# Output among the output gates, three residual buffers, an earlier merge and the first head's weights first: a hybrid decoder block on eight cores

### What does this kernel compute?

```python
def hybrid_layer(x, ...):                       # x (16, 2048, 1024) float32, one layer
    xn = rms_norm(x, g_pre)
    proj = einsum("bsd,de->bse", xn, w_in)      # r_x r_z m_x m_z m_o m_i m_f gate_r gate_m
    u = causal_dwconv(r_x, rg_conv_w, rg_conv_b)                    # 4 taps
    h_r = rg_lru(u, headwise(u, rg_w_a) + rg_b_a, headwise(u, rg_w_x) + rg_b_x, rg_lambda)
    y_r = h_r * silu(r_z)
    c = silu(causal_dwconv(m_x, ml_conv_w, ml_conv_b))
    q, k, v = heads(c @ w_q), heads(c @ w_k) / 16, heads(m_x @ w_v) # 4 heads of 256
    h_m = mlstm_chunkwise(q, k, v, m_i + b_i, log_sigmoid(m_f + b_f))   # chunks of 128
    h_m = head_norm(sigmoid(m_o) * h_m) * ml_norm_g + ml_skip * c
    y_m = h_m * silu(m_z)
    y = sigmoid(gate_r) * (y_r @ w_branch_r) + sigmoid(gate_m) * (y_m @ w_branch_m)
    return x + rms_norm(y @ w_out, g_post)
```

### Which lines change?

It has five parts. The four output steps of a tile each come one gap earlier in the last period of the next tile. The first two merge steps of a tile (GM and GR of block 0) move from the next tile's first period to the last two gaps of the tile's own last period, in all tiles but the last; the merge's other steps move up. The residual rows use three buffers in place of two; the third one is the buffer of the norm's rows, whose load for the first 128 rows of a tile comes later in the step list. The five small transfers are each split into the first head's part, put in front of or among the first weights, and the other heads' part, put after all of them; two semaphores replace five. The product of q and k weights (QW) of heads 1 to 3 moves from the middle of its period to the end of the period before it.

```diff
@@ -105,9 +105,9 @@
     gaps = [[] for _ in range(10)]
     if t > 0:
         merge = [(k, t - 1, d, 0) for d in range(KC) for k in ("GM", "GR", "BM", "BR")]
-        counts = ((1, 0, 1, 1, 1, 2, 1, 1, 1, 1), (1, 1, 1, 1, 1, 1, 1, 1, 1, 1),
-                  (1, 1, 1, 1, 1, 1, 1, 1, 1, 0), (0, 1, 1, 1, 0, 0, 0, 0, 0, 0))
-        done = sum(sum(c) for c in counts[:h])
+        counts = ((0, 1, 1, 1, 1, 1, 1, 1, 1, 1), (1, 1, 1, 1, 1, 1, 1, 1, 1, 1),
+                  (1, 1, 1, 1, 1, 1, 1, 1, 1, 0), (0, 1, 1, 0, 0, 0, 0, 0, 0, 0))
+        done = 2 + sum(sum(c) for c in counts[:h])
         for gap, n in zip(gaps, counts[h]):
             for _ in range(n):
                 gap.append(merge[done])
@@ -133,8 +133,12 @@
     if h == 3 and t > 0:
         p = t - 1
         for s in range(NSUB):
-            gaps[5 + s] += [("WO", p, s, 0), ("WO", p, s, 1), ("WM", p, s, 0)]
-            gaps[6 + s] += [("WY", p, s, 0)]
+            gaps[4 + s] += [("WO", p, s, 0), ("WO", p, s, 1), ("WM", p, s, 0)]
+            gaps[5 + s] += [("WY", p, s, 0)]
+    if h == 3 and t < NT - 1:
+
+        gaps[8] += [("GM", t, 0, 0)]
+        gaps[9] += [("GR", t, 0, 0)]
     return gaps
 
 
@@ -164,7 +168,7 @@
         yield ("RB", *prev, 1)
     yield ("CV", t, h, 0)
     yield ("CV", t, h, 1)
-    if t == 0:
+    if not prev:
         yield ("QW", t, h, 0)
     if prev:
         yield ("ET", *prev, 0)
@@ -213,6 +217,8 @@
         yield from gaps[5 + s]
     yield ("L2", t, h, 3)
     yield from gaps[9]
+    if t == 0 and h < 3:
+        yield ("QW", t, h + 1, 0)
 
 
 def steps(NT):
@@ -389,15 +395,14 @@
         return es.enter_context(nc.semaphore(name))
 
 
-    ld_const, ld_wif, ld_wa, ld_wx, ld_wq, ld_wk, ld_wv = [
-        sem(n) for n in ("ld_const", "ld_wif", "ld_wa", "ld_wx", "ld_wq", "ld_wk", "ld_wv")]
+    ld_const, ld_wif, ld_head0, ld_heads = [sem(n) for n in ("ld_const", "ld_wif", "ld_head0", "ld_heads")]
     ld_ring = [sem("ld_ring%d" % i) for i in range(NRING)]
     st_ring = [sem("st_ring%d" % i) for i in range(NRING)]
     ld_cast = [sem("ld_cast%d" % i) for i in range(NRING)]
     ld_gpost = sem("ld_gpost")
     ld_x = [sem("ld_x0"), sem("ld_x1"), sem("ld_x2"), sem("ld_x3")]
-    ld_res = [sem("ld_res0"), sem("ld_res1")]
-    st_out = [sem("st_out0"), sem("st_out1")]
+    ld_res = [sem("ld_res0"), sem("ld_res1"), sem("ld_res2")]
+    st_out = [sem("st_out0"), sem("st_out1"), sem("st_out2")]
 
     pe_xT, pe_if, pe_gt, pe_rx, pe_ru, pe_rg, pe_rz = [
         sem(n) for n in ("pe_xT", "pe_if", "pe_gt", "pe_rx", "pe_ru", "pe_rg", "pe_rz")]
@@ -561,6 +566,12 @@
             return (xt[:, k, :] if k < 3 else obuf[:]), ld_x[k], 16
         return xt[:, 0, :], ld_x[0], 16 * (k - 2)
 
+    def res_rows(k):
+
+
+        t, s = divmod(k, 4)
+        return ((1, 2 * t), (2, t), (0, t), (1, 2 * t + 1))[s]
+
     def yr_slot(t, c):
         return (KC * t + c) % NYR
 
@@ -638,8 +649,8 @@
                 proj(empty_bank("mz", n), st, t, i, s, xn).then_inc(pe_mz, 1)
             elif st == "QW":
 
-                q.wait_ge(ld_wq, 16)
-                q.wait_ge(ld_wk, 16)
+                q.wait_ge(ld_head0, 80)
+                q.wait_ge(ld_heads, 80 if i > 0 else 0)
                 for e in range(2):
                     b = empty_bank("qw", 2 * g + e)
                     for kc in range(2):
@@ -664,7 +675,6 @@
                                                   cbf[:, kc, s2 * 128:(s2 + 1) * 128], ident[:]))
                 inst.then_inc(pe_kb, 1)
             elif st == "VV":
-                q.wait_ge(ld_wv, 16)
                 b = empty_bank("vv", n)
                 for s2 in (2 * s, 2 * s + 1):
                     o = (s2 % 2) * 256
@@ -729,8 +739,6 @@
                     inst = mm(b, dgR[:, s, jj, :], rxb[:, s, jj:jj + T], jj == 0, jj == 3)
                 inst.then_inc(pe_ru, 1)
             elif st == "RG":
-                q.wait_ge(ld_wa, 16)
-                q.wait_ge(ld_wx, 16)
                 q.wait_ge(a_u, 2 * n + 2)
                 c = 2 * i + s
                 mm(empty_bank("ra", n), wa[:, c, :], ubf[:, s, :], True, True).then_inc(pe_rg, 1)
@@ -1139,13 +1147,16 @@
                 q.wait_ge(a_xs, k - 3)
                 q.tt(rstd[:, s:s + 1], ms[:, s:s + 1], neghalf[:, 0:1], ALU.pow).then_inc(p_rstd, 1)
                 if k == 3:
-                    small = {0: (wqT, wqkv_d[0], ld_wq), 1: (wkT, wqkv_d[1], ld_wk), 2: (wv[:], wqkv_d[2], ld_wv),
-                             3: (wa[:], wgate_d[0], ld_wa), 4: (wx[:], wgate_d[1], ld_wx)}
+
+                    small = ((wqT, wqkv_d[0]), (wkT, wqkv_d[1]), (wv[:], wqkv_d[2]), (wa[:], wgate_d[0]),
+                             (wx[:], wgate_d[1]))
                     for k2, ld in enumerate(ahead[4:]):
+                        if k2 < 3:
+                            for dst, src in small[2 * k2:2 * k2 + 2]:
+                                q.dma(dst[:, 0:2], src[:, 0:2]).then_inc(ld_head0, 16)
                         first_weights(*ld)
-                        if k2 in small:
-                            dst, src, s_ld = small[k2]
-                            q.dma(dst, src, max_dma_last_dim=4096).then_inc(s_ld, 16)
+                    for dst, src in small:
+                        q.dma(dst[:, 2:8], src[:, 2:8], max_dma_last_dim=4096).then_inc(ld_heads, 16)
             elif st in ("DM", "DR"):
 
                 buf, hist, dg, row0 = (mxb, hisM, dgM, PV_MCW) if st == "DM" else (rxb, hisR, dgR, PV_RCW)
@@ -1206,8 +1217,9 @@
             elif st == "WY":
                 k = 4 * t + i
                 q.wait_ge(v_ob, 2 * k + 2)
-                q.wait_ge(ld_res[k % 2], 16 * (k // 2 + 1))
-                q.tt(xt[:, 1 + k % 2, :], obuf[:], xt[:, 1 + k % 2, :], ALU.add).then_inc(p_out, 1)
+                b, used = res_rows(k)
+                q.wait_ge(ld_res[b], 16 * (used + 1))
+                q.tt(xt[:, b, :], obuf[:], xt[:, b, :], ALU.add).then_inc(p_out, 1)
 
 
     def sync_program(eng):
@@ -1240,18 +1252,23 @@
             if k < 4 * NT:
                 if k >= 4:
                     q.wait_ge(a_xs, k)
+                if k >= 8 and k % 4 == 0:
+
+                    q.wait_ge(st_out[0], 16 * (k // 4 - 2))
                 xin, ld, value = x_rows(k)
                 q.dma(xin, x_d[rows(k // 4, k % 4), :]).then_inc(ld, 16)
 
         def residual_rows(k):
             if k < 4 * NT:
-                q.wait_ge(a_xs, 4)
-                q.wait_ge(st_out[k % 2], 16 * (k // 2))
-                q.dma(xt[:, 1 + k % 2, :], x_d[rows(k // 4, k % 4), :]).then_inc(ld_res[k % 2], 16)
+                b, used = res_rows(k)
+                q.wait_ge(a_xs, min(4 * (k // 4 + 3), 4 * NT) if b == 0 else 4)
+                q.wait_ge(st_out[b], 16 * used)
+                q.dma(xt[:, b, :], x_d[rows(k // 4, k % 4), :]).then_inc(ld_res[b], 16)
 
         def store_rows(k):
+            b = res_rows(k)[0]
             q.wait_ge(p_out, k + 1)
-            q.dma(out_d[rows(k // 4, k % 4), :], xt[:, 1 + k % 2, :]).then_inc(st_out[k % 2], 16)
+            q.dma(out_d[rows(k // 4, k % 4), :], xt[:, b, :]).then_inc(st_out[b], 16)
 
 
 
@@ -1259,15 +1276,23 @@
         for x, (st, t, i, s) in enumerate(STEPS):
             if st == "WY":
                 store_at.setdefault(min(x + 2, len(STEPS) - 1), []).append(4 * t + i)
-                reload_at.setdefault(min(x + 4, len(STEPS) - 1), []).append(4 * t + i + 2)
+
+                if i != 2:
+                    reload_at.setdefault(min(x + 4, len(STEPS) - 1), []).append(4 * t + (3, 5, 0, 4)[i])
+                elif t == NT - 2:
+                    reload_at.setdefault(min(x + 4, len(STEPS) - 1), []).append(4 * t + 6)
+            elif st == "MZ" and i == 3 and s == 1 and t > 0:
+                reload_at.setdefault(x, []).append(4 * (t - 1) + 2)
         for dst, src in ((ident32[:], cid_d), (pv[:], pvec_d), (bif[:], bif_d), (maskT[:], cmask_d)):
             q.dma(dst, src).then_inc(ld_const, 16)
         for k in range(4):
             input_rows(k)
         q.dma(wif32, wif_d).then_inc(ld_wif, 16)
         for x, (st, t, i, s) in enumerate(STEPS):
-            if st == "X2" and 4 * t + s >= 3:
+            if st == "X2" and (s < 3 or t == 0) and 4 * t + s >= 3:
                 input_rows(4 * t + s + 1)
+            elif st == "MZ" and i == 0 and s == 1 and t > 0:
+                input_rows(4 * (t + 1))
             elif st == "QW" and i == 0:
                 q.dma(gpost_bc[:], gpost_d.partition_broadcast(128)).then_inc(ld_gpost, 16)
             elif st == "QW" and i == 1:
@@ -1283,8 +1308,9 @@
                 weights(*ld)
         for k in range(NRING):
             q.wait_ge(st_ring[k], 16 * nstore[k])
-        q.wait_ge(st_out[0], 16 * 2 * NT)
+        q.wait_ge(st_out[0], 16 * NT)
         q.wait_ge(st_out[1], 16 * 2 * NT)
+        q.wait_ge(st_out[2], 16 * NT)
 
     block = es.enter_context(nc.Block())
```

### What did one profiled run look like?

The page is one execution under the profiler, slowest core; times in us unless marked ns, Lnnn a source line. Parts: engine busy times, 40 slices in busy tenths (PEclk is TensorE's granted clock), DMA queues, the critical chain, the costliest instruction groups (busy, mean ns, idle before and its releaser), DMA issues.

```text
span 1679.1 us, 27693 instructions; the slowest of 8 cores (1648.3 to 1679.1 us)
## 1 busy us (share of the span) xinstructions
PE 1535.6 (91%) x8800; PEld 809.7 (48%) x8800; DVE 1008.9 (60%) x2260; ACT 1042.2 (62%) x1725; POOL 490.5 (29%) x1162
## 2 busy tenths in 40 slices
PE   4788899898999999999999989999899999999795
PEld 2444455444555445555455445554455554545342
DVE  3456566566576656675566656666567665666532
ACT  4667657574677756676566746767566765666411
POOL 6333324333222251124222232222512233220303
PEclk9789799999999999999999989999999999999898
DMA  8975457787544384444644455443734446333653
GB/s 163 217 166 146 92 136 174 187 190 230 181 136 138 93 259 122 132 143 134 219 131 127 121 181 175 133 143 90 257 119 140 126 138 214 111 116 113 209 180 126
DMA packets 128695, 260.53 MB, mean 155 GB/s; under 512 B 14376, under 2 KB 14760, under 8 KB 128552
## 3 DMA queue, kind: packets, MB, share of 16 engines
q1 hardware_dynamic: 115928, 235.69, 44.9%
q0 software_dynamic: 12624, 23.07, 9.4%
HBM read 244.02 MB, written 37.75 MB: 168 GB/s over the span
## 4 chain that ended last, share of the span: by engine, by line
PE 52%; DVE 18%; DMA 11%; issue 7%; ACT 6%; POOL 4%; SPq 1%; DVEq 0%; POOLq 0%; ACTq 0%
PE ps L575 51%; DMA wbf<-s_ring 5%; DVE s_ti L77 4%; DMA s_xt<-x 2%; DVE s_a2s L66 2%; DMA out<-s_xt 2%; POOL s_xt L66 2%; DVE s_scm L74 2%; DMA s_wx<-wgate 2%; DVE s_Cst L74 1%; DVE s_obuf L74 1%; DVE s_ymT L66 1%; ACT L63 1%; POOL s_rs L66 1%; DVE s_to_ L74 1%
## 5 line engine op out<-in xcount | busy, mean ns | idle before, releaser
L575 PE MATMUL ps<-s_xnT,s_ring 128*128 128x512 bf16 x3072 | 710.3, 382 | 10.2 <-DVE s_obuf L74 5.2
L575 PEld LDWEIGHTS ps<-s_xnT,s_ring 128*128 128x128 bf16 x3072 | 300.2, 99 | 359.0 <-issue 30.0
L63 ACT ACT_TABLE_LOAD x107 | 137.3, 1283 | 50.5 <-PE ps L575 48.0
L74 DVE SCALAR_TENSOR_TENSOR s_ti<-ps,s_ti 128x512 f32<-128x512 f32 x64 | 44.1, 689 | 170.4 <-ACT s_tz L63 170.4
L66 POOL TENSOR_TENSOR s_rs<-s_epsv,s_neghalf 128x4 f32<-128x4 f32 x32 | 32.6, 1020 | 381.5 <-DVE s_epsv L74 381.4
L63 ACT ACTIVATE s_hn<-s_to_,s_nmr,s_rs 128x256 bf16<-128x256 f32 x128 | 66.3, 588 | 120.9 <-DVE s_nmr L74 120.9
L63 ACT ACTIVATE s_trm<-ps 128x512 f32<-128x512 f32 x128 | 77.0, 601 | 100.7 <-PE ps L575 100.6
L575 PE MATMUL ps<-s_ring,s_yT 128*128 128x512 bf16 x512 | 122.9, 395 | 11.9 <-DMA s_ring<-wbf 10.0
L575 PE MATMUL ps<-s_ring,s_xnT 128*128 128x256 bf16 x1024 | 126.5, 278 | 0.0
L575 PE MATMUL ps<-s_ymT,s_ring 128*128 128x512 bf16 x512 | 120.9, 379 | 4.9 <-DVE s_scm L74 2.1
L71 POOL TENSOR_SCALAR s_scm<-s_c,s_pv 128x512 f32<-128x512 f32 x64 | 44.3, 692 | 273.9 <-DVE s_ymT L66 273.9
(11 more groups left out here) (156 smaller groups left out, 2648.0 us busy)
## 6 DMA issues: line engine op xcount, KB each, us to landing
s_ring<-wbf SPq DMA_DIRECT2D x624, 256.0 KB, 3.0
s_xt<-x SPq DMA_DIRECT2D x63, 512.0 KB, 4.8
s_ring<-wbig POOLq DMA_DIRECT2D x80, 256.0 KB, 7.3
wbf<-s_ring SPq DMA_DIRECT2D x80, 256.0 KB, 5.2
out<-s_xt SPq DMA_DIRECT2D x32, 512.0 KB, 5.9
s_yT<-wqkv POOLq DMA_DIRECT2D x2, 512.0 KB, 12.8
s_obuf<-x SPq DMA_DIRECT2D x1, 512.0 KB, 10.4
s_wv<-wqkv POOLq DMA_DIRECT2D x1, 512.0 KB, 22.5
```

The source lines that it names most:

```text
L63: return self.on(self.eng.activation(out, in_, func, **kw))
L74: return self.on(self.eng.scalar_tensor_tensor(out, a, s, b, op0, op1))
L575: return q.on(eng.matmul(out, lhsT, rhs, start=start, stop=stop))
```

### What were the times without the change?

| | us |
|---|---|
| median of 3 runs | 1689.41 (1684.37 to 1778.65) |
| the profiled execution's own time | 1680.74 |
| its span (slowest core, core 1) | 1679.1 |
| PE busy | 1535.6 (91%) |
| ACT busy | 1042.2 (62%) |
| DVE busy | 1008.9 (60%) |
| GpSimd busy | 490.5 (29%) |

### What was expected?

The prediction took the kernel to be bound by TensorE (PE). About 20 us at the seven seams and net 5 us in the first period, together about 25 of some 1688 us, gave 1664 us, range 1646 to 1684.

### What happened to the run time?

Change in run time: +0.74%.

The changed kernel took 1697.79 us (median of 20 runs, 1688.82 to 1706.34), the kernel before 1685.82 us in the same runs. The ratio is 1.0074, with a 95% interval of 1.0057 to 1.0092. Five of the 20 executions of the kernel before took 1779 to 1898 us, in a slower state of the chip, and all ratios in this document compare executions outside it. The forecast was 1664 us.

A forecast was written before the change was run, and what follows sets the result against it.

The forecast's parts named there:

- the output: At the seven seams, output one gap earlier with a third buffer, plus moved merge matmuls: about 20 us won.
- the first tile: First period: small weights loaded first remove a 7.41 us PE wait; 2 to 3 us may return; net 5 us.
- The seam: Between one tile and the next: some 3 of 5 to 6 us PE idle goes at each of seven, about 20 us.
- the two gate steps: Two merge matmul groups, about 3.5 us of PE work from the next period, placed where VectorE needs the time.
- The estimate: First tile's load queue ends some 10 us behind 55.84; PE may wait 2 to 3 us for other heads' parts.
- The strongest way to slower: Early output meets unfinished merged channels, gate steps delay ScalarE at the seam; each tile loses 3 us: about 1705 us.

### Why was the prediction wrong?

**The main cause.** The kernel took 1697.79 us, 1.0074 of the time before, where 1664 was forecast. The early merge cost more than the early output won. Moving the output one gap earlier, with a third residual buffer, and nothing else gave 0.9892 of the time before, 18 us less. Adding only the shift of the later merge steps turned that into 1.0044, about 25 us more. In the trace BR of block 0, the matmul that reads the recurrence rows, then waits 2 us for them in each of seven tiles (14 us in a core), and it had no such wait before; waits for ring weights and other small ones make up the rest. The split of the loss between these waits is read from the trace, not tried one by one; that the shift as a whole makes it, on top of the early output, was tried. So of the forecast's terms the output won 18 us where 20 were expected, the early merge cost about 25 where nothing was set down, and the first tile cost 6 where it was to give back 5.

**The seam.** The prediction expected 20 us from PE's idle time where one tile ends and the next begins: about 3 us a tile, waits and slower matmuls behind them. The size was right. With the early output alone the five middle tiles became 14.6 us shorter, 2.9 us each; the waits for the late readout and for the copied projection fell from 9.6 to 0.5 us in them, and the kernel won 18 us. But the prediction gave part of the credit to the two gate steps put into the seam "where VectorE needs the time". They won nothing there: with them, and all else left in place, the kernel took 0.9927, against 0.9892 without. The early output had already emptied the seam.

**The step that failed.** The prediction counted the two gate steps as about 3.5 us of PE work "taken out of the next period", and set down no price for what this does to the steps that stay. The list of merge steps closed up behind the removed ones, and BM and BR came to stand two gaps earlier than they had. In the first period of a tile the last recurrence rows of the tile before still need two projections, a tanh and two VectorE steps. In the kernel before 7 us of PE work, GR and BM among it, stood between those projections and BR, so that BR came 5 us after the rows were ready (rows at 613.39, BR at 618.45 in the kernel with the early output alone, whose merge steps stand as before). That slack hid the dependence, and the profile showed no wait. With BR right behind the projections and two short matmuls, it waits 1.98 us. It is BR's place that counts and not the work taken away: with the gate steps left in the next tile, ahead of the projections, and only the rest moved up, the wait and the loss are the same (1.0044).

**The first tile.** The prediction expected a net gain of 5 us from loading the first head's weights first: a wait of 7.41 us goes, and 2 to 3 us come back. The wait went, as forecast. What came back was 13.4 us on the mean of the cores, 15.7 in the slowest, and this part alone cost 0.37% (0.12 to 0.62), about 6 us. The estimate put the end of the queue of first loads some 10 us behind 55.84 us, the end of the old wait. From issue to landing the other heads' parts took (changed kernel, issues of the first 90 us; size, median us):

```profile
s_yT<-wqkv POOLq DMA_DIRECT2D x2, 384.0 KB, 37.0
s_wv<-wqkv POOLq DMA_DIRECT2D x1, 384.0 KB, 41.1
...
s_wa<-wgate POOLq DMA_DIRECT2D x1, 192.0 KB, 43.4
s_wx<-wgate POOLq DMA_DIRECT2D x1, 192.0 KB, 48.8
```

They were issued from 29.70 us on, in this order (timeline of GpSimd):

```profile
29.70 1.57 POOL L87 DMA_DIRECT2D s_yT<-wqkv  x2
31.13 0.83 POOL L87 DMA_DIRECT2D s_wv<-wqkv  x1
31.82 0.71 POOL L87 DMA_DIRECT2D s_wa<-wgate  x1
32.38 0.69 POOL L87 DMA_DIRECT2D s_wx<-wgate  x1
```

Read one by one, q's part landed at 64.7 us and k's at 69.4 (35.0 and 39.0 us after their issue; 37.0 is the median of the two), v's at 72.2, the recurrence gates' at 75.2 and 81.1. PE asked for the product at 65.5 us. The product reads q and k alone, but it waits for one semaphore that counts all five, so of its 15.7 us some 4 went to weights that it reads and 11.7 to weights that it didn't need yet.

Two things were wrong in the estimate. It took the queue's end to stay where it was: in the kernel before, the last of these loads did land at 66.7 us (67.1 on the mean of the cores), but with the split loads the same weights, in 24 transfers in place of 19, ended at 81.1 us (77.6 on the mean; 76.9 and 77.9 in the two other runs with split loads, 67 to 69 in all runs with whole ones). Why they took some 10 us longer was not tried. And it did not read the wait's count. A semaphore of their own for q and k was not tried either. What was tried is the product put back into the middle of its period, with the split loads kept: the wait fell from 13.4 to 5.5 us on the mean of the cores, and tile 0's last period began at 175.9 us, against 182.1 with the whole change and 176.6 with loads and product both as before. So the split loads by themselves cost nothing that shows; the product asked for too early does. The kernel's ratio went from 1.0074 to 1.0050, with intervals that overlap.

The Trainium skill, "DMA: Bandwidth & Descriptors", section "Queues, rings and completion order", says that each DMA engine takes turns between the queues that have work for it. The trace agrees: from 60 to 81.2 us, while the other heads' parts landed, the GpSimd queue moved 2.20 MB and the SyncE queue 1.81 MB. Within the GpSimd queue the parts landed in the order of their issue, the last of the first weights at 59.9 us and the parts behind it.

**The strongest way to slower.** The prediction's own case for a slower kernel named the output meeting merged channels that weren't finished, and late gate steps at the seam, for 1705 us. Its total came near the 1698 measured, but by luck, for the place was another: the merge met recurrence rows that weren't finished, in the first period of the next tile, while the waits at the seam went.

**The sum.** Output 0.9892, early merge 1.0042 / 0.9892 = 1.0152 on top of it, loads 1.0037: the product is 1.0079, against 1.0074 measured for the whole change, which is within the noise. The middle factor is itself a remainder, so the sum shows only that the loads add to the rest; the early merge without the early output was not run. Open is why the two gate steps at the seam cost 0.35% (the intervals, 0.9875 to 0.9908 and 0.9907 to 0.9948, just touch), and why this does not show on top of the shifted merge, which costs 1.5% with them and without. In the profiled executions tile 0's last period begins at 177.5 us into the span with them and at 173.2 without, and the five middle tiles are 4.7 us longer (mean of the cores).

### What carries over to other kernels?

When a step is taken out of an in-order list, look at what closes up behind it: for each step that moves up, find the last instruction that makes its input, and read from the trace how much slack there was. A wait that isn't in the profile is not a proof of slack; the distance has to be read. And a transfer put in front of a queue puts others behind: look for the first reader of those, and for all that its semaphore counts, and don't take a queue of split transfers to end when the whole ones did.

### What did the runs show of the hardware?

While PE stood for the other heads' weights in the first tile, the mean busy share of the DMA engines was 1.07 by the profile's count. The stretch on the changed kernel and, of the kernel before, the stretch behind its wait for the small weights (window, its length, busy time of PE, PEld, DVE, ACT, POOL, clock, DMA share, GB/s):

```profile
65.00:82.00 17.00, 1.29 (x7) 0.59 (x5) 2.65 (x12) 1.94 (x3) 0.00 (x0) 0.50 1.07 189
```

```profile
56.00:72.00 16.00, 12.28 (x87) 8.36 (x86) 8.74 (x27) 12.56 (x20) 4.92 (x16) 0.71 1.07 217
```

Both have a DMA share of 1.07, but 189 GB/s in one and 217 in the other, so the same share did not mean the same rate. The cause wasn't looked for. In the first stretch, with PE idle for 15.7 us, the granted clock is 0.50, which is the lower level of 1.2 GHz. It was still 0.50 from 82 to 87 us, after the matmuls had begun again, and 0.98 from 87 to 92: the first 32 projection matmuls took 9.64 us, where the kernel before took 7.83.
